# Four pairs of rows of the output projection as seven half products instead of eight

## The edit

Rows 2 to 9 are done in four pairs. For a pair, the weight block is a 2 x 2 matrix of halves (2 output rows by 2 halves of the 16 input chunks), and the operand a 2 x 2 matrix (chunk halves by column halves). Each column range is split in two parts `c`, each of these in two sides of `wo` columns (269 in layer 0, 261 in layer 1; the parts overlap by one column). VectorE makes four sums of operands once a layer, in `XT[l]`, and four sums of weights per pair; TensorE does seven products of 2 x 8 matmuls; ScalarE copies a pair of banks three times per pair, and VectorE adds six results to the residual.

```diff
+OUT_PAIRS = (2, 4, 6, 8)
+OWS_O = 3572
+OS2_O = OWS_O + 3 * 512
+OS4_O = OS2_O + 2 * 269
...
+        wo = lambda l: (W - 30 - 32 * l + 2) // 4
+        o_quad = lambda l, c, side: cb(l, 0)[0] + side * (wo(l) - 1) + c * (2 * wo(l) - 1)
+        o_sum = lambda l, i: XT[l][:, :, :].rearrange("p k w -> p (k w)")[:, (i - 1) * 16 * wo(l):i * 16 * wo(l)].rearrange("p (k c w) -> p k c w", k=8, c=2)
+        o_wsum = lambda i: Ub(OWS_O + i * 512, 1024)
+        o_snap = lambda l, i: Uf(OS2_O if i == 2 else OS4_O, 2 * wo(l)).rearrange("p (c w) -> p c w", c=2)
...
+        def o_x(l, k, n, side):
+            s, z = side * (wo(l) - 1), cb(l, 0)[0]
+            row = Ub(SC0_O, W - 30).unsqueeze(1)[:, :, 0:W - z] if PHYS[k] is None else CT[l][:, PHYS[k]:PHYS[k] + n, z:W]
+            return row.rearrange("p k (c w) -> p k c w", c=2)[:, :, :, s:s + wo(l)]
+        def out_segments(l, side):
+            out = []
+            for c in range(2):
+                q = o_quad(l, c, side)
+                for b in range(3):
+                    lo, hi = max(q + side, CUTS[b]), min(q + wo(l), CUTS[b + 1])
+                    if lo < hi:
+                        out.append((c, lo - q, lo, hi, b))
+            return out
+        def out_cycles():
+            return list(zip(list(OUT_PAIRS) + [None], [None] + list(OUT_PAIRS)))
...
-                for m in range(KC - WTAIL):
+                for m in range(OUT_PAIRS[0]):
                     i = next(number)
                     for b in range(3):
                         one(i, m, b)
+                seven_out(l)
                 ws = [next(number) for _ in range(WTAIL)]
                 for b in range(3):
                     for t in range(WTAIL):
                         one(ws[t], KC - WTAIL + t, b)
                         if b and t == 2:
                             ones(l, "n", b - 1, sums_n, 0, width(*cb(l, b - 1)))
+            def seven_out(l):
+                A, B, E, ws, turn, n = {}, {}, {}, {}, [0], wo(l)
+                def next_pair():
+                    turn[0] += 1
+                    return (0, 4, 6)[(turn[0] - 1) % 3]
+                def quad_of(k, c, side):
+                    lo = o_quad(l, c, side)
+                    return catv(l, k, lo, lo + n)
+                def product(name, m, out, lhs, rhs, first):
+                    for c in range(2):
+                        for k in range(8):
+                            ins = e.matmul(out[:, c, 0:n], lhsT=lhs[:, 128 * k:128 * k + 128], rhs=rhs(k, c), start=first and k == 0, stop=k == 7, skip_group_check=not first)
+                    ins.then_inc(*filled.up(l, "out " + name, m))
+                def half(i, k):
+                    return wb_t[:, i % NWB, 1024 * k:1024 * k + 1024]
+                def P1(m):
+                    ws[m] = [next(number) for _ in range(2)]
+                    A[m] = pair_of_banks((l, "oA", m), next_pair())
+                    B[m] = pair_for_scalar((l, "oB", m), 2)
+                    weights(ws[m][0])
+                    product("P1", m, A[m], half(ws[m][0], 0), lambda k, c: quad_of(k, c, 0), True)
+                def P3(m):
+                    p.wait_ge(*a_out.at(l, "snap4", m))
+                    p.wait_ge(*v_osum.at(l, m, 4))
+                    product("P3", m, A[m], o_wsum(2), lambda k, c: quad_of(8 + k, c, 1), False)
+                def P4(m):
+                    p.wait_ge(*v_res.at(l, "z22", m, 2))
+                    p.wait_ge(*v_ot.at(l, 4))
+                    product("P4", m, E[m], half(ws[m][1], 1), lambda k, c: o_sum(l, 4)[:, k, c, :], False)
+                    filled.note("w", ws[m][1])
+                def P6(m):
+                    p.wait_ge(*a_out.at(l, "B", m))
+                    p.wait_ge(*v_osum.at(l, m, 2))
+                    p.wait_ge(*v_ot.at(l, 2))
+                    product("P6", m, A[m], o_wsum(1), lambda k, c: o_sum(l, 2)[:, k, c, :], False)
+                def P2(m):
+                    p.wait_ge(*a_out.at(l, "B", m))
+                    product("P2", m, B[m], half(ws[m][0], 1), lambda k, c: quad_of(8 + k, c, 0), False)
+                def P5(m):
+                    p.wait_ge(*a_out.at(l, "snap2", m))
+                    p.wait_ge(*v_osum.at(l, m, 4))
+                    p.wait_ge(*v_ot.at(l, 1))
+                    product("P5", m, A[m], o_wsum(0), lambda k, c: o_sum(l, 1)[:, k, c, :], False)
+                    filled.note("w", ws[m][0])
+                def P7(m):
+                    weights(ws[m][1])
+                    E[m] = pair_of_banks((l, "oE", m), next_pair())
+                    p.wait_ge(*v_osum.at(l, m, 3))
+                    p.wait_ge(*v_ot.at(l, 3))
+                    product("P7", m, E[m], half(ws[m][1], 0), lambda k, c: o_sum(l, 3)[:, k, c, :], True)
+                for cur, prev in out_cycles():
+                    if cur is not None:
+                        P1(cur)
+                    if prev is not None:
+                        P3(prev)
+                        P4(prev)
+                    if cur is not None:
+                        P6(cur)
+                        P2(cur)
+                        P5(cur)
+                        P7(cur)
...
+            def copied_out(l, name, m, out, bank):
+                e.activation(out=out, in_=bank, func=AF.Identity).then_inc(*a_out.up(l, name, m))
+            def pair_at(l, name, m):
+                i = banks.of((l, name, m, 0))
+                return ps_t[:, i:i + 2, 0:wo(l)]
+            def squared(l, m):
+                for b in range(3):
+                    a.wait_ge(*v_res.at(l, "out", m, b))
+                    square(l, "n", m, b, *cb(l, b))
             def mix_out(l):
-                for m, b in OUT_ORDER:
+                for m in range(OUT_PAIRS[0]):
+                    squared(l, m)
+                for cur, prev in out_cycles():
+                    if cur is not None:
+                        a.wait_ge(*filled.at(l, "out P1", cur))
+                        pair_free(l, "oB", cur)
+                        copied_out(l, "B", cur, pair_at(l, "oB", cur), pair_at(l, "oA", cur))
+                        a.wait_ge(*filled.at(l, "out P6", cur))
+                        if prev is not None:
+                            a.wait_ge(*v_res.at(l, "out", prev + 1, 2))
+                        copied_out(l, "snap2", cur, o_snap(l, 2), pair_at(l, "oA", cur))
+                        a.wait_ge(*filled.at(l, "out P5", cur))
+                        copied_out(l, "snap4", cur, o_snap(l, 4), pair_at(l, "oA", cur))
+                    if prev is not None:
+                        squared(l, prev)
+                        squared(l, prev + 1)
+                for m, b in OUT_ORDER[3 * (KC - WTAIL):]:
...
+            def out_sums(l):
+                runs = ((4, 12, 3), (7, 15, 1), (3, 11, 1), (2, 10, 1), (0, 8, 2))
+                for i in (3, 2, 1, 4):
+                    if i != 3:
+                        v.wait_ge(*v_ot.at(l, 3 if i == 2 else 2))
+                    for k, k2, n in runs:
+                        if i == 3:
+                            for c in list(range(k, k + n)) + list(range(k2, k2 + n)):
+                                for b in range(3):
+                                    if c < 4:
+                                        v.wait_ge(*a_cat.at(l, "pool", c, b))
+                                    elif c < 10 and b:
+                                        v.wait_ge(*a_cat.at(l, "pw", c - 4, b))
+                                    elif c < 10:
+                                        v.wait_ge(*v_cat.at(l, "mask", c - 4))
+                                    else:
+                                        v.wait_ge(*v_cat.at(l, "sc", c - 10, b))
+                        t = lambda j: o_sum(l, j)[:, k:k + n, :, :]
+                        x, y, op = {3: lambda: (o_x(l, k2, n, 1), o_x(l, k, n, 1), ALU.subtract),
+                                    2: lambda: (t(3), o_x(l, k, n, 0), ALU.add),
+                                    1: lambda: (o_x(l, k2, n, 1), t(2), ALU.subtract),
+                                    4: lambda: (o_x(l, k2, n, 0), t(2), ALU.subtract)}[i]()
+                        e.tensor_tensor(out=t(i), in0=x, in1=y, op=op).then_inc(*v_ot.up(*((l, i) if k == 0 else (l, i, k))))
+            def out_weights(l, m, only):
+                i0, i1 = OUT_TILE[l * KC + m], OUT_TILE[l * KC + m + 1]
+                a11, a12 = wb_t[:, i0 % NWB, 0:1024], wb_t[:, i0 % NWB, 1024:2048]
+                a21, a22 = wb_t[:, i1 % NWB, 0:1024], wb_t[:, i1 % NWB, 1024:2048]
+                v.wait_ge(*s_w[i0 % NWB].at(i0))
+                v.wait_ge(*s_w[i1 % NWB].at(i1))
+                for n in only:
+                    out, x, y, op, before = {1: (o_wsum(0), a21, a22, ALU.add, "P5"), 2: (o_wsum(1), o_wsum(0), a11, ALU.subtract, "P6"),
+                                             3: (a21, a11, a21, ALU.subtract, None), 4: (o_wsum(2), a12, o_wsum(1), ALU.subtract, "P3")}[n]
```

(55 more changed lines are left out.)

## The program it belongs to

```python
h = h + jnp.concatenate([y_a, y_b, y_c], axis=-1) @ w_out     # 2048 x 2048, bf16 operands here
...
hn = rmsnorm(h, norm_ffn)
up = hn @ w_up                                                # (B, S, 2*D_FF)
upc, new_ffn = causal_dwconv(st_ffn, up, ffn_conv)
h = h + (jax.nn.silu(upc[..., :D_FF]) * upc[..., D_FF:]) @ w_down
```

## The kernel as it stood

| | before |
|---|---|
| time, median of 3 (us) | 2889.01 (2887.14 to 3322.26) |
| profiled execution: its own time / span (us) | 2887.66 / 2886.1 |
| PE busy | 2813.9 us, 97% |
| DVE busy | 2028.1 us, 70% |
| ACT / POOL busy | 1124.4 us, 39% / 524.9 us, 18% |
| chain that ended last: PE | 91% |
| of it L743 (up) / L507 (input) / L840 (down) / L702 (output projection) | 36% / 31% / 12% / 8% |
| window 350 to 457 us (output projection, layer 0): PE / DVE / ACT / POOL busy | 107.00 / 37.23 / 24.45 / 44.39 us |

### Its profile

How to read it: one execution, slowest core, us unless ns; L and a number is a source line. 1 busy time by engine, 2 the same in 40 slices (tenths; PEclk the granted TensorE clock), 3 DMA queues, 4 the chain that set the end, 5 groups by cost and what they waited for, 6 DMA issues and landing times.

```text
span 2886.1 us, 61339 instructions; the slowest of 8 cores (2879.6 to 2886.1 us)
## 1 busy us (share of the span) xinstructions
PE 2813.9 (97%) x22571; PEld 2117.8 (73%) x22571; DVE 2028.1 (70%) x3413; ACT 1124.4 (39%) x1802; POOL 524.9 (18%) x751
## 2 busy tenths in 40 slices
PE   6999999999999999999999999989999999999997
PEld 3566666788888888866666666668888888887664
DVE  3475529798888898864544754478888888887456
ACT  4123123444444444445541421224444444444465
POOL 0230142000000000034322302410000000001531
PEclk9999999999999999999999999999999999999998
DMA  8734686468888888885356347765788888887833
GB/s 202 158 77 75 105 171 140 73 137 190 199 206 201 184 204 202 186 183 110 56 114 133 63 84 114 156 127 94 166 207 207 196 197 194 204 202 164 179 64 122
DMA packets 180884, 436.47 MB, mean 151 GB/s; under 512 B 41328, under 2 KB 76912, under 8 KB 180592
## 3 DMA queue, kind: packets, MB, share of 16 engines
q0 software_dynamic: 70016, 213.48, 45.3%
q1 hardware_dynamic: 105552, 212.10, 22.5%
q10 hardware_dynamic: 5024, 6.98, 0.9%
HBM read 535.62 MB, written 102.48 MB: 221 GB/s over the span
## 4 chain that ended last, share of the span: by engine, by line
PE 91%; DVE 4%; issue 2%; DMA 1%; ACT 1%; SPq 1%; DVEq 0%; POOL 0%; ACTq 0%; POOLq 0%
PE ps L743 36%; PE ps L507 31%; PE ps L840 12%; PE ps L702 8%; PE ps L852 2%; PE ps L608 1%; DMA h<-xT 1%; SPq L2012 1%; DVE U L1687 0%; DVE h L1774 0%; DVE xb L1603 0%; DMA wb<-w_in 0%; DVE xa L1569 0%; DVE U L1432 0%; ACT U L1001 0%
## 5 line engine op out<-in xcount | busy, mean ns | idle before, releaser
L507 PE MATMUL ps<-xa,wb 128*128 128x364 bf16 (+7 forms) x3264 | 511.3, 316 | 23.8 <-DMA wb<-w_in 16.1
L507 PE MATMUL ps<-xb,wb 128*128 128x364 bf16 (+6 forms) x3264 | 497.5, 312 | 2.3 <-DVE xb L1679 2.1
L507 PEld LDWEIGHTS ps<-xa,wb 128*128 128x128 bf16 x3264 | 317.9, 98 | 206.0 <-issue 31.8
L507 PEld LDWEIGHTS ps<-xb,wb 128*128 128x128 bf16 x3264 | 318.0, 98 | 172.1 <-issue 5.6
L1662 DVE SCALAR_TENSOR_TENSOR h<-h,cstt 128x1056 f32<-128x1056 f32 (+1 forms) x328 | 425.6, 1297 | 18.9 <-DVE h L1662 2.3
L743 PE MATMUL ps<-U,h 128*128 128x270 bf16 (+1 forms) x2624 | 332.1, 278 | 7.5 <-DVE xa L1709 6.4
L1140 ACT ACTIVATE h<-ps 128x540 f32<-128x540 f32 (+1 forms) x328 | 201.3, 614 | 252.0 <-PE ps L743 247.1
L743 PEld LDWEIGHTS ps<-U,h 128*128 128x128 bf16 x2624 | 257.2, 98 | 55.3 <-issue 8.2
L1108 ACT ACTIVATE U<-h 128x364 bf16<-128x364 f32 (+4 forms) x270 | 133.6, 495 | 308.3 <-DVE h L1503 249.3
L1958 POOL TENSOR_TENSOR U<-U 128x364 f32<-128x364 f32 (+4 forms) x231 | 197.8, 860 | 296.9 <-ACT U L1108 275.6
L1140 ACT ACTIVATE ps<-ps 128x540 f32<-128x540 f32 (+3 forms) x146 | 87.2, 597 | 418.4 <-PE ps L743 285.8
(11 more groups left out here) (199 smaller groups left out, 3953.9 us busy)
## 6 DMA issues: line engine op xcount, KB each, us to landing
wb<-w_up POOLq DMA_DIRECT2D x176, 512.0 KB, 8.9
wb<-w_in POOLq DMA_DIRECT2D x68, 512.0 KB, 6.6
h<-hspill SPq DMA_DIRECT2D x64, 536.0 KB, 9.0
hspill<-h SPq DMA_DIRECT2D x64, 536.0 KB, 10.2
h<-hspill SPq DMA_DIRECT2D x64, 520.0 KB, 9.4
hspill<-h SPq DMA_DIRECT2D x64, 520.0 KB, 10.0
wb<-w_down POOLq DMA_DIRECT2D x64, 512.0 KB, 7.2
wb<-w_out POOLq DMA_DIRECT2D x32, 512.0 KB, 8.8
```

The lines of the kernel that those rows point to most:

```text
L507: ins = e.matmul(out, lhsT=lhs(k), rhs=rhs(k), start=first and k == ks[0], stop=key is not None and k == ks[-1])
```

## Expected

The prediction took TensorE to bound the output projection stage. From 2889 us it took off 14 us of removed matmul work and added 5 us of costs, giving 2880 us, range 2873 to 2893.

## Measured

Change in run time: +0.43%.

| | before | after |
|---|---|---|
| time, median (us) | 2888.07 (6 runs) | 2900.28 (6 runs) |
| ratio after / before | | 1.0043, 95% interval 1.0033 to 1.0054 |
| profiled execution: its own time / span (us) | 2887.66 / 2886.1 | 2900.08 / 2898.2 |
| PE busy | 2813.9 us, 97% | 2808.0 us, 97% |
| DVE busy | 2028.1 us, 70% | 2106.2 us, 73% |

The kernel got 12 us slower. (Executions that were disturbed as a whole are left out of the ratios, and of the medians under the experiments; that is why a highest time of 3322 us stands in the first table.) The output projection itself grew by 5.0 + 5.7 = 10.7 us. The other 1.4 us of the two spans' difference of 12.1 lie outside it, where single cores of one run of before differ by more (2879.6 to 2886.1 us).

A forecast was written before the change was run, and what follows sets the result against it.

The forecast's parts named there:

- strongest rival: VectorE's operand sums on odd rows run at the f32 rate, 21 us; P6 9 us late a layer; 2898 us.
- That TensorE bounds the output projection, and what the change takes off it: Output projection's matmuls follow each other; 12.3% fewer streamed columns in rows 2 to 9 save 14.2 us, all on the path.
- The start of the seven products: Before P6: 12 us of VectorE operand sums a layer, P6 at about 357 us, 1 to 2 us idle a layer.
- The feared case: Same as the strongest rival: sums over odd rows at the f32 rate, 21 us in place of 12 a layer.
- The steady cycle: Within the pairs: VectorE's 6 us of adds and 2.7 us of weight sums fit in 12.8 us of TensorE.
- The switch back to plain rows: Behind the last pair, where TensorE returns to plain rows: may cost 1 us.

## Review

### Why the prediction was wrong

Forecast were 2880 us and a small gain; measured were 2900 us, a loss of 12 us. The time is near the 2898 us that the prediction gave for its strongest rival, sums at the f32 rate, but that rival did not happen; the loss has another cause.

**That TensorE bounds the output projection, and what the change takes off it: right, a little less than said.** The change takes columns off TensorE's matmuls; 14.2 us were forecast from them (12.3% fewer over eight rows that took 58.8 and 57.0 us). In the trace after, a half product of 16 matmuls follows the other every 1.85 us in layer 0 and 1.79 us in layer 1, so the 28 of a layer take 51.8 and 50.2 us: 13.8 us less. About 1 us of that is too much, since the old time per row holds the norm's six small matmuls, which stay.

**The start of the seven products: right.** VectorE must sum operands and weights before the first product that reads sums (P6) can begin. Forecast were 12 us of operand sums and P6 at about 357 us, with 1 to 2 us of idle a layer. The sums took 10.8 us, P6 started at 357.7 us, and the idle was 1.1 and 1.3 us. The feared case, that rows of 269 columns cost VectorE the f32 rate, did not come: 1614 elements took 1.00 us, as fast as even rows. The Trainium skill, Vector Engine (DVE) Microarchitecture Reference, section 5.1, says of two sources that "4-byte alignment makes no difference" and that a pair of elements may span two rows of odd length; the trace agrees.

**The steady cycle "fits, with under 1 us of slack ahead of P5": missed, 4.5 us.** In each pair of rows the product P5 needs a snapshot that ScalarE copies out of PSUM. Four times it waited 1.1 us for that copy, which waited for VectorE's last add for the pair before, which came late because a sum of two weight halves had taken 3.1 us in place of 0.68. With GpSimd's sums cut to two columns these waits were gone.

**The switch back to plain rows "may cost 1 us": the step that failed, 11.6 us of wait and 3.7 us of slow clock.** This is the main cause of the loss. The first plain row behind the pairs takes, in each layer, a PSUM bank that VectorE must first read for the last pair. VectorE gets to it 5 us late, because its three adds ahead of it, whose inputs both lie in SBUF, took 5.79 us while GpSimd summed squares; with GpSimd's sums cut to two columns (the norm then lacks those rows) the same adds took 0.84 us and the kernel 2882.7 us. Moved ahead of those three adds, the add that frees the bank took 0.85 us in the middle of GpSimd's sums, and the kernel 2889.2 us. TensorE stood still for 5.8 and 5.7 us, and then ran 4.9 and 5.0 us at a mean granted clock of 0.62 and 0.64, worth 4.9 x 0.38 + 5.0 x 0.36 = 3.7 us. With nothing changed but the bank in which the plain rows start, the wait and the slow clock were gone and the kernel took 2887.8 us, 12.5 us less.

**The error behind both misses.** VectorE's prices were right as durations, but they were taken from the up projection, where GpSimd is busy 19 us of 220 (480 to 700 us), all of it with issues of weight loads. In the output projection it is busy 44 us of 107, 39 of them with sums. Before the change that did no harm in the rows the change touches, since VectorE's adds there all read PSUM, and GpSimd's sums came one at a time. The change brought VectorE instructions with both inputs in SBUF into these rows, and by finishing two rows at a time it packed GpSimd's sums into bursts of two triples of 2.5 us. The trace of the kernel before held a warning: in the last rows of the same stage VectorE's multiplications for the norm (L1569) read `h` and `rstd`, both in SBUF, and the longest took 1494 ns in place of 587, beside one GpSimd sum of 0.89 us.

```profile
L1569 DVE SCALAR_TENSOR_TENSOR xa<-h,cstt,rstd x48: 568/587/1494, 437.3 to 478.9; 128x364 bf16<-128x364 f32 x32, 128x352 bf16<-128x352 f32 x16
```

The Trainium skill, SBUF — State Buffer, section "Who interferes with whom", says that a VectorE instruction with two SBUF inputs contends with a GpSimd instruction that reads SBUF, and that of two that share this port pair the one that comes second blocks fully. The trace agrees as to which kinds meet, and the 1494 ns fit one sum waited for. In the bursts the waits have other lengths: 2.80 us for an add of 77 columns, where one GpSimd sum takes 0.84 us and three stand in a row, but 2.04 us for the next add, which ended before its triple did. What sets the length in a burst is not shown.

**The sum.** -13.8 + 4.5 (P5) + 2.4 (first P6) + 11.6 + 3.7 = 8.4 us, against 10.7 us by which the two stages grew; with the norm's matmuls taken out some 1.3 us are left, not explained. With bank and GpSimd's sums both out of the way the stage got 9.5 us shorter than before the change and the kernel took 2880.2 us: the saving is real, and all of it went into the two waits and the clock behind them. That this is the number once forecast for the change itself is in part luck, since the forecast counted from 2889 us and the runs of before beside this one had a median of 2887.2 us. How a kernel that keeps the full norm gets there was not tried.

### What to carry to other kernels

Take an instruction's price from a stretch in which the other engines do what they will do where it goes: here VectorE's instructions with both inputs in SBUF cost up to 12 times their own time while GpSimd summed, and those that read PSUM were not held up. Look for the kind in the old trace first: a group whose longest instruction is far above its median (587 and 1494 ns here) says that something holds it up. Where a pipelined block ends, look up which bank or buffer the next block takes first, and who still has to read it; here another starting bank was worth 12.5 us. And when work is regrouped, ask what becomes bursty on the engines behind it: sums that had come one every 2.4 us came six at a time, and weight loads that GpSimd issues came late (2.8 us of waits once TensorE no longer stood still, 0.3 us with the sums cut).

### What the runs showed of the hardware

- While GpSimd ran three f32 sums of 346 to 364 columns back to back (2.5 us), a VectorE add of 77 f32 columns from SBUF took 2.80 us in place of 0.23, and a bf16 weight sum of 1024 elements 3.13 us in place of 0.68. The next add, of 191 columns, took 2.04 us in place of 0.35 and ended before the triple beside it. An f32 add that reads one input from PSUM took its usual time in the middle of such a triple (three of them 0.85 us). Beside a single sum of 0.89 us, in the kernel before, an instruction of this kind took 1.49 us in place of 0.59.
- In a gap of 5.8 us in which TensorE did nothing, the granted clock fell from 1.00 to 0.50; it averaged 0.62 over the 4.9 us behind the gap and was 1.00 after that. After waits of 1.2 us it stayed at 1.00.
- bf16 sums over rows of 269 elements, half of them starting at an odd element, ran at 1614 elements in 1.00 us, the rate of even rows (2160 in 1.27 us).
